# A decoder layer on 8 cores: projections spread over more attention batches, casts between the projection groups

## The edit

The six casts of the input weights that are not needed for the first groups become steps (`wc`) between the K and V groups of slot 0. The row of biases of the modulation gets a second buffer. The steps of slots 2 to 7 are woven slot by slot into batches 5 to 27, 28 to 67, 68 to 115, 116 to 153, 154 to 187 and 188 to 221, and the feed-forward network into batches 222 to 543. In a batch with causal masks the mask matmuls of both pairs stand ahead of the scores of both. At the end, the mixed rows of the last slot are loaded earlier without the last head's part, which VectorE writes straight into the tile, and the output projection and first normalisation of the last slot move ahead by one group of the down-projection or more.

```diff
@@ -116,10 +116,10 @@
         out += two("k", j, 1, h) + x_steps(j, 0, 2 * h, 2 * h + 2)
     out += [("kst", j, 1)]
     for h in range(4):
-        out += two("k", j, 0, h) + zn1[h:h + 1]
+        out += two("k", j, 0, h) + zn1[h:h + 1] + ([("wc", 4 + h)] if j == 0 else [])
     out += [("kst", j, 0)]
     for tb in range(4):
-        out += two("v", j, 1, tb) + zn2[tb:tb + 1]
+        out += two("v", j, 1, tb) + zn2[tb:tb + 1] + ([("wc", 8 + tb)] if j == 0 and tb < 2 else [])
     out += [("vst", j, 1)]
     for tb in range(4):
         out += two("v", j, 0, tb) + (x_steps(j + 1, 1, 2 * tb, 2 * tb + 2) if j + 1 < NSLOT else [])
@@ -255,7 +255,9 @@
     mods = [s for i in range(2, 6) for s in mod_steps(i)]
     rest = spread(rest, casts[2:], 5)
     rest = spread(rest, mods, 3)
-    order += weave(attention(5, 136), rest + [("tr1",)])
+    cuts = [rest.index(("k", j, 1, 0, 0)) for j in range(2, NSLOT)] + [len(rest)]
+    for k, (n0, n1) in enumerate(((5, 28), (28, 68), (68, 116), (116, 154), (154, 188), (188, 222))):
+        order += weave(attention(n0, n1), rest[0 if k == 0 else cuts[k]:cuts[k + 1]] + ([("tr1",)] if k == 5 else []))
     zn1, zn2, sg = z_tail(NSLOT - 1)
     a0 = stage_a(0)
     fill = zn1 + [("pad",)] * 6 + zn2 + a0 + [("ml", 1)] + sg[:2]
@@ -265,12 +267,12 @@
         fill += stage_gu(j)
         if j + 1 < NSLOT - 1:
             fill += stage_a(j + 1) + stage_dt(j)
-    order += weave(attention(136, len(BATCHES)), fill)
+    order += weave(attention(222, len(BATCHES)), fill)
     last = NSLOT - 1
     d = [down(last - 1, g) for g in range(8)]
-    order += [("tail",)] + d[0] + [("epb", last, 3, 1), ("epc", last, 3, 1), ("epd", last, 3, 1)] + d[1]
-    order += [("ep2", last, 3, 1), ("fin", last, 3), ("mst", last, 3), ("ml", last)] + d[2] + d[3] + stage_a(last) + d[4]
-    order += [("ln1b", last, 0), ("ln1b", last, 1)] + d[5] + [("ln1b", last, 2), ("ln1b", last, 3)]
+    order += [("tail",), ("ml", last)] + d[0] + [("epb", last, 3, 1), ("epc", last, 3, 1), ("epd", last, 3, 1)] + d[1]
+    order += [("ep2", last, 3, 1)] + d[2] + [("fin", last, 3)] + stage_a(last) + d[3] + [("ln1b", last, 0), ("ln1b", last, 1)]
+    order += d[4] + [("ln1b", last, 2), ("ln1b", last, 3)] + d[5]
     order += down_and_t(last - 1) + stage_gu(last)
     for g in range(8):
         order += down(last, g)
@@ -446,7 +448,7 @@
         Kst = [b16(73728 + 4096 * t, 2048).rearrange("p (h n) -> p h n", h=4) for t in range(2)]
         Vst = [b16(81920 + 4160 * t, 2080).rearrange("p (h k e) -> p h k e", h=4, k=4) for t in range(2)]
         Qst = b16(90240, 2048).rearrange("p (h n) -> p h n", h=4)
-        brow = f32(94336, 1024)
+        brow = [f32(94336, 1024), f32(143488, 1024)]
         wch = [f32(98432 + 4096 * i, 1024) for i in range(4)]
         gv = [f32(114816 + 2048 * t, 512) for t in range(4)]
         vn = b16(123008, 2048).rearrange("p (t n) -> p t n", t=4)
@@ -489,7 +491,7 @@
         all_rdy = sem("all_rdy")
         lam_sum, lam_exp, lam_rdy, silu_c = sem("lam_sum"), sem("lam_exp"), sem("lam_rdy"), sem("silu_c")
         wch_ld = [sem("wch_ld%d" % b) for b in range(4)]
-        brow_ld, mod_used, mod_acc, fold_rdy = sem("brow_ld"), sem("mod_used"), sem("mod_acc"), sem("fold_rdy")
+        brow_ld, mod_used, mod_acc, fold_rdy = [sem("brow_ld%d" % i) for i in range(2)], sem("mod_used"), sem("mod_acc"), sem("fold_rdy")
         f_mm, fev_a, fev_d = sem("f_mm"), sem("fev_a"), sem("fev_d")
         x_ld = [sem("x_ld%d" % k) for k in range(8)]
         x_mod = sem("x_mod")
@@ -594,7 +596,8 @@
 
             for q in range(4):
                 chunk_load(q)
-            e.dma_start(out=brow[0:1, :], in_=b_ada[0:1, 0:1024]).then_inc(brow_ld, 16)
+            for i in range(2):
+                e.dma_start(out=brow[i][0:1, :], in_=b_ada[0:1, PARTS[i] * 1024:PARTS[i] * 1024 + 1024]).then_inc(brow_ld[i], 16)
             n_mst = 0
             ends = {}
             for i, t in enumerate(TILES):
@@ -612,9 +615,10 @@
                             x_load(0, kc)
                         wi_load(2)
                         wi_load(3)
-                    if step[2] == 0 and step[1] > 0:
-                        e.wait_ge(mod_acc, step[1])
-                        e.dma_start(out=brow[0:1, :], in_=b_ada[0:1, PARTS[step[1]] * 1024:PARTS[step[1]] * 1024 + 1024]).then_inc(brow_ld, 16)
+                    i = step[1]
+                    if step[2] == 0 and i > 1:
+                        e.wait_ge(mod_acc, i - 1)
+                        e.dma_start(out=brow[i % 2][0:1, :], in_=b_ada[0:1, PARTS[i] * 1024:PARTS[i] * 1024 + 1024]).then_inc(brow_ld[i % 2], 16)
                 elif kind == "x":
                     j, t, kc = step[1:]
                     tau = 2 * j + 1 - t
@@ -684,9 +688,10 @@
                 elif kind == "ml":
                     j = step[1]
                     group_done(e, ("a", j - 1, 3, 1))
+                    nh = 3 if j == NSLOT - 1 else 4
                     for b in range(2):
-                        e.wait_ge(mst_d[b], 32 * (j + 1))
-                    e.dma_start(out=mixT[:, 0:4, :], in_=mixs[j, :, 0:4, :]).then_inc(mix_ld, 16)
+                        e.wait_ge(mst_d[b], 32 * j + 16 * ((nh + 1 - b) // 2))
+                    e.dma_start(out=mixT[:, 0:nh, :], in_=mixs[j, :, 0:nh, :]).then_inc(mix_ld, 16)
                     e.wait_ge(gost_d, 16 * (j + 1))
                     e.dma_start(out=mixT[:, 4:8, :], in_=mixs[j, :, 4:8, :]).then_inc(mix_ld, 16)
                 elif kind == "yst":
@@ -716,23 +721,28 @@
                     e.wait_ge(kr_ld[r], 16 * (en // NR + 1))
                 if n == FIRST[j]:
                     e.wait_ge(q_ld[j % 2], 16 * (j // 2 + 1))
+                masks = [[(t,) + seen(n, 2 * pair + t) for t in range(2)] for pair in range(2)]
+                masks = [[x for x in pair if x[2] is not None] for pair in masks]
                 for pair in range(2):
                     g = 2 * n + pair
-                    after(e, p_rdy, g - 1)
-                    edges = [(t,) + seen(n, 2 * pair + t) for t in range(2)]
-                    masks = [(t, tb, mask) for t, tb, mask in edges if mask is not None]
-                    bank = [ps[2 * (g % 2) + m] for m in range(2)]
+                    if masks[pair]:
+                        after(e, p_rdy, g - 1)
                     for m in range(2):
-                        for t, tb, mask in masks:
+                        for t, tb, mask in masks[pair]:
                             c = t * 256 + tb * 128
-                            e.matmul(out=bank[m][:, c:c + 128], lhsT=identb[:, :], rhs=mask[:, :], start=t == masks[0][0], stop=False,
-                                     skip_group_check=True)
+                            e.matmul(out=ps[2 * (g % 2) + m][:, c:c + 128], lhsT=identb[:, :], rhs=mask[:, :],
+                                     start=t == masks[pair][0][0], stop=False, skip_group_check=True)
+                for pair in range(2):
+                    g = 2 * n + pair
+                    if not masks[pair]:
+                        after(e, p_rdy, g - 1)
                     for t in range(2):
                         kt = (starts[pair] + t) % 8
                         for m in range(2):
-                            ins = e.matmul(out=bank[m][:, t * 256:t * 256 + 256], lhsT=Kr[r][64 * m:64 * m + 64, kt * 128:kt * 128 + 128],
+                            ins = e.matmul(out=ps[2 * (g % 2) + m][:, t * 256:t * 256 + 256],
+                                           lhsT=Kr[r][64 * m:64 * m + 64, kt * 128:kt * 128 + 128],
                                            rhs=QT[j % 2][64 * m:64 * m + 64, h, half * 256:half * 256 + 256],
-                                           start=(t == 0 and not masks), stop=True, skip_group_check=True)
+                                           start=(t == 0 and not masks[pair]), stop=True, skip_group_check=True)
                     ins.then_inc(s_rdy, 1)
 
             def values(n):
@@ -847,6 +857,8 @@
                         tile_loaded(e, "wo", j, dh)
                         if dh == 0:
                             e.wait_ge(mix_ld, 32 * (j + 1))
+                            if j == NSLOT - 1:
+                                evacuated(e, ("fin", j, 3))
                     for c in range(4 * half, 4 * half + 4):
                         ins = e.matmul(out=bk, lhsT=mixT[:, c, tb * 128:(tb + 1) * 128], rhs=tile_of("wo", j, dh)[:, c, :],
                                        start=(c == 0), stop=(c == 7))
@@ -892,10 +904,14 @@
         def act_program(e):
             e.wait_ge(ld_ccol, 16)
             e.activation(out=cact, in_=cact, func=AF.Silu).then_inc(silu_c, 1)
-            for s in range(10):
+
+            def wi_cast(s):
                 e.wait_ge(wst_ld[s % 2], 16 * (s // 2 + 1))
                 e.activation(out=W[WI_ORDER[s // 2]][:, 4 * (s % 2):4 * (s % 2) + 4, :], in_=wst[s % 2].rearrange("p (k n) -> p k n", k=4),
```

(13 more changed lines are left out.)

## What the kernel has to compute

```python
mod = silu(c) @ w_ada + b_ada                       # (B, 6D), D = 1024
sh1, sc1, g1, sh2, sc2, g2 = jnp.split(mod, 6, axis=-1)
h = modulate(x, sh1, sc1)                           # x * (1 + scale) + shift
q, k, v_a, z = split(h @ w_in)                      # 512 | 512 | 512 | 1024
a = diff_attention(q, k, v_a, lam)                  # causal, 4 heads, 2 softmax maps of 64, values of 128:
                                                    # (softmax(q1 k1^T / 8) - lam * softmax(q2 k2^T / 8)) v
a = rms_norm(a, subln_g) * (1.0 - lam_init)
u, vs = split(gelu(z))                              # spatial gating in chunks of 128 tokens, 4 groups
g_out = u * (tril(w_s) @ layer_norm(vs) + b_s)
x = layer_norm(ALPHA * x + (1.0 + g1) * (concat(a, g_out) @ w_out))
h = modulate(x, sh2, sc2)
f = (silu(h @ w_gate) * (h @ w_up)) @ w_down        # 1024 -> 2816 -> 1024
x = layer_norm(ALPHA * x + (1.0 + g2) * f)
```

## Where the time went without the edit

| | before |
|---|---|
| median of 3 runs | 2640.45 us (2635.7 to 2640.95) |
| the profiled execution | 2641.09 us |
| its span on the slowest core | 2639.5 us |
| TensorE matmuls busy | 2403.4 us, 91% of the span |
| VectorE busy | 1301.6 us, 49% |
| ScalarE busy | 1290.8 us, 49% |
| GpSimd busy | 526.5 us, 20% |
| share of TensorE in the chain that ended last | 75% |

### Its profile

How to read it: one execution, slowest core, us unless ns; L and a number is a source line. 1 busy time by engine, 2 the same in 40 slices (tenths; PEclk the granted TensorE clock), 3 DMA queues, 4 the chain that set the end, 5 groups by cost and what they waited for, 6 DMA issues and landing times.

```text
span 2639.5 us, 56450 instructions; the slowest of 8 cores (2629.1 to 2639.5 us)
## 1 busy us (share of the span) xinstructions
PE 2403.4 (91%) x20428; PEld 1339.8 (51%) x20428; DVE 1301.6 (49%) x2634; ACT 1290.8 (49%) x1453; POOL 526.5 (20%) x392
## 2 busy tenths in 40 slices
PE   2588899999998899999999999999999999999896
PEld 1244455555554555555555555555555555555442
DVE  4265775674576445345445434444433344343564
ACT  1224455555555555555555545555555555554010
POOL 0021230221222130014005100500320050033054
PEclk9799999999999899999999999999999999999898
DMA  8857889979646545345553655554464455445342
GB/s 242 232 164 158 186 192 207 228 177 221 170 133 218 203 146 171 131 170 187 173 175 130 217 163 176 172 187 158 158 215 157 156 176 186 154 155 181 123 167 83
DMA packets 179925, 461.74 MB, mean 175 GB/s; under 512 B 17478, under 2 KB 55110, under 8 KB 159948
## 3 DMA queue, kind: packets, MB, share of 16 engines
q1 hardware_dynamic: 103052, 303.44, 36.0%
q10 hardware_dynamic: 73728, 135.30, 17.1%
q0 software_dynamic: 2880, 19.40, 5.8%
HBM read 431.20 MB, written 65.67 MB: 188 GB/s over the span
## 4 chain that ended last, share of the span: by engine, by line
PE 75%; DVE 10%; issue 5%; DMA 4%; ACT 3%; POOL 1%; SPq 1%; ACTq 1%; DVEq 0%; POOLq 0%
PE pst L870 22%; PE pst L751 16%; PE pst L881 11%; PE pst L733 9%; PE pst L851 3%; PE pst L803 3%; PE pst L810 2%; PE pst L817 2%; PE pst L831 2%; ACT PT L923 2%; PE pst L824 2%; DMA Kr<-KTs 1%; DMA R<-w_ada 1%; PE pst L858 1%; DMA R<-w_in 1%
## 5 line engine op out<-in xcount | busy, mean ns | idle before, releaser
L923 ACT ACTIVATE PT<-pst 128x1024 bf16<-128x1024 f32 x1088 | 1053.5, 1024 | 685.4 <-PE pst L733 683.6
L870 PE MATMUL pst<-R 128*128 128x512 bf16 x2816 | 652.1, 380 | 27.2 <-DVE R L1195 14.5
L751 PE MATMUL pst<-Vr,PT 128*128 128x129 bf16 x8448 | 581.1, 221 | 4.8 <-DVE Ocp L1119 4.3
L751 PEld LDWEIGHTS pst<-Vr,PT 128*128 128x128 bf16 x8448 | 486.3, 98 | 121.0 <-issue 120.6
L870 PEld LDWEIGHTS pst<-R 128*128 128x128 bf16 x2816 | 264.8, 98 | 311.9 <-issue 41.4
L733 PE MATMUL pst<-QT,Kr 64*128 64x256 bf16 x4352 | 354.3, 274 | 18.9 <-ACT PT L923 17.9
L881 PE MATMUL pst<-R 128*128 128x512 bf16 x1408 | 327.3, 382 | 2.5 <-DVE R L1203 2.0
L733 PEld LDWEIGHTS pst<-QT,Kr 64*128 64x128 bf16 x4352 | 161.6, 94 | 237.9 <-issue 211.6
L1195 DVE SCALAR_TENSOR_TENSOR R<-R,pst 128x512 f32<-128x512 f32 x176 | 120.9, 687 | 324.2 <-ACT R L982 324.0
L982 ACT ACTIVATE R<-pst 128x512 f32<-128x512 f32 x176 | 105.3, 598 | 240.9 <-PE pst L870 235.2
L1203 DVE SCALAR_TENSOR_TENSOR R<-R,pst 128x512 bf16<-128x512 f32 x176 | 121.0, 688 | 201.2 <-PE pst L870 199.5
(11 more groups left out here) (109 smaller groups left out, 2075.5 us busy)
## 6 DMA issues: line engine op xcount, KB each, us to landing
Vr<-Vs ACTq DMA_DIRECT2D x256, 260.0 KB, 5.2
Kr<-KTs ACTq DMA_DIRECT2D x256, 256.0 KB, 4.4
R<-wg_b SPq DMA_DIRECT2D x40, 1024.0 KB, 7.5
R<-wu_b SPq DMA_DIRECT2D x40, 1024.0 KB, 7.9
R<-xT SPq DMA_DIRECT2D x128, 256.0 KB, 11.6
R<-wd_b SPq DMA_DIRECT2D x32, 1024.0 KB, 8.1
R<-w_ada SPq DMA_DIRECT2D x48, 512.0 KB, 10.2
R<-wo_b SPq DMA_DIRECT2D x16, 1024.0 KB, 8.2
```

The costliest lines, as they stand in the source:

```text
L751: ins = e.matmul(out=Oacc(m, tb), lhsT=PT[n % 2][:, pair, m, t, tb * 128:(tb + 1) * 128], rhs=Vr[r][:, (starts[pair] + t) % 8, 0:129], sta ...
L870: ins = e.matmul(out=bk, lhsT=tile_of(wk, j, fg)[:, kc, fl * 128:(fl + 1) * 128], rhs=hT2[:, kc, :], start=(kc == 0), stop=(kc == 7))
L923: e.activation(out=dst, in_=src, func=AF.Exp, scale=0.125).then_inc(p_rdy, 1)
```

## Measured

New time over old: 1.0067, so slower.

The changed kernel takes 2655.06 us (median of 4 runs, 2652.37 to 2659.75), beside 2639.01 us before: the ratio is 1.0067, with a 95% interval of 1.0052 to 1.0082. It is 16 us slower, where 34 us less were forecast.

What follows compares the result with a forecast made beforehand. The prediction took TensorE to bound the kernel almost everywhere, so gains had to come from its idle time. Casts 17, bias rows 1, projections 9, masks 1 and end 6 us sum to 34 us: 2640 - 34 = 2606 us, range 2588 to 2622 us.

Steps and rivals of the forecast that it cites:

- the gain of 9 us net from thinning the projections: 264 to 792 us: spacing the groups cuts TensorE's waits for evacuations into two banks; 9 us net of about 26 us excess.
- The premise: TensorE bounds the kernel almost everywhere: Between 1320 and 1584 us TensorE is busy 255.4 of 264 us, ScalarE 144.1; gains must come from TensorE's idle time.
- The casts between the groups, with 17 us kept: At the start: banks come free earlier, second value half ends near 102 instead of 121.6 us; 17 of 19.6 us kept.
- The 6 us at the end: At the end: waits of 5.4 us for normalised rows and 2.7 us for attention rows mostly go; 6 us.
- The 1 us of the masks: In batches with causal masks: putting the masks first gives some 1 us.
- The way to the other side: Denser feed-forward weave makes each group wait for VectorE, adding 40 us over some 1600 us: 2646 us; chance of slower 0.03.
- a gain of 24 us at start and end: Start and end: 17 us from the casts, 1 us from the second row of biases, 6 us at the end.
- a weave term: Thinning the projections, with fewer batches left to space the feed-forward network: 9 us net gained.
- the 25 us forecast for them: Everything but the weave: casts 17 us, bias rows 1 us, masks 1 us, end 6 us.

## Looking back

### Why the prediction was wrong

**The main cause.** The new weave spreads the projections thinly between the attention batches, and the kernel's weave function deals out 8 units of this filler ahead of time at the end of every run of batches (4 units are 4 matmuls of 512 columns). Where a batch gets some 4 units, such a lump crowds the two banks that all filler shares, and the batches behind it get nothing: 57 of the batches 28 to 221 have no group of filler, where 33 had none before. The new weave alone, in the kernel before, took 2661.5 and 2663.0 us, 0.86% more. With the old weave put back in the changed kernel it took 2628.7 to 2633.2 us, 0.32% less than before. And without the advance of 8 units the new weave cost nothing on the mean of the cores (2607.2 us, the old weave 2608.1 us), where with the advance it cost 20 us (2643.7 and 2623.4 us). So it is not the thinner projections and the denser feed-forward part, taken together, as both are there without the advance too, but thin filler dealt out in lumps.

The trace shows both sides of a lump. In the changed kernel, batches 28 to 221, 26.5 of 28.8 us of TensorE's waits for the exponentials stand behind a batch without filler, and 13.8 of 17.2 us of its waits for evacuations of filler at the end of a run, where the lump falls. The second side decides between the weaves. Dropping the advance took 12.6 us off the waits for the exponentials in the new weave and 22.0 us in the old; but the waits for evacuations fell by 14.4 us in the new and rose by 9.7 us in the old, where the ordinary batches, those with 5 to 8 units of filler, then wait for a bank (33.5 us of such waits with the advance, 45.5 us without it).

**The step that failed: the gain of 9 us net from thinning the projections.** The prediction took TensorE's idle time there as waits for evacuations into two banks, which spacing would shrink, and looked at the mean filler per batch. Instead of 9 us gained, the new weave alone cost 23 us. The mechanism exists, but it was not the only one: between batches 5 and 543 the new weave alone took these waits from 86.8 to 77.9 us, which is 9 us, and against them stood three costs that the sum hadn't. The waits for the exponentials rose from 20.0 to 27.2 us, the waits for loads, mostly of the rings of K and V, from 1.5 to 12.2 us, and the clock took 5 us more (18.3 to 23.5 us of busy time lost at 1.2 GHz). These make 23 us; with 6 us of small waits and other busy time on top and the 9 us off, they are the 20.2 us by which the stretch grew. The first of them could be read before: in 264 to 1056 us of the kernel before, the largest entry of TensorE's waits is for the exponentials (us in total, times, longest):

```profile
PE pst L733 <- ACT PT L923: 12.4, 31, 1.3
```

The lumps are not all of this step's failure either. Without the advance the waits for evacuations are 64.1 us in the new weave and 95.3 us in the old, 31 us less; but those for the exponentials are 19.6 and 6.1 us, those for loads 13.7 and 1.2 us, which takes back 26 of the 31 us, and on the mean of the cores the new weave is better by 0.9 us only.

**The premise: TensorE bounds the kernel almost everywhere, as ScalarE is busy only 144.1 of 264 us.** True of the average, wrong of a batch without filler. There ScalarE does 5 exponentials in 4.72 us, one in 1.02 us and then one per 0.925 us, and a batch needs two, 1.85 us; TensorE's own work in it is 0.61 us of scores and 0.86 to 1.08 us of values. So it waits: 0.52 us, and then 0.32 us, in two such batches in a row at 545 and 547 us. The Trainium skill, "ScalarE: Activation LUTs", section "What ACT_TABLE_LOAD costs", gives 186 ns + 0.833 ns per element for an activation with immediate scale and bias and an overlap of about 93 ns back to back: as an estimate 1039 ns for 1024 elements and 946 ns each in a row. This case's trace has 1022 ns and 925 ns, within 3%. The share of busy time was read for the whole stretch; what bounds must be read in the thinnest batch.

**The casts between the groups, with 17 us kept.** The mechanism was right and showed at once: the wait of 26.2 us for the K evacuation was gone, the second value half ended at 96.4 us instead of 121.6 us on the slowest cores of the two profiled executions, against a forecast of 102 us. But only 5.7 us were left at the first batch (162.2 instead of 167.9 us, mean of cores). The next link of the chain took most of it back. VectorE's row of steps, core 2 of the changed kernel (DVE), and TensorE's (PE) tell it:

```profile
83.28 0.69 DVE L1095 CAST R<-pst 128x512 bf16<-128x512 f32 x1 [1.10 <-PE pst L820]
113.00 1.15 DVE L1080 TENSOR_SCALAR R<-R,cols 128x512 bf16<-128x512 f32 x2 [29.03 <-DMA R<-xT]
114.06 0.68 DVE L1095 CAST R<-pst 128x512 bf16<-128x512 f32 x1
```

```profile
103.92 1.89 PE L834 MATMUL pst<-R 128*128 128x512 bf16 x8
114.89 7.01 PE L834 MATMUL pst<-R 128*128 128x512 bf16 x24 [9.08 <-DVE R L1095]
121.74 8.56 PE L841 MATMUL pst<-R 128*128 128x512 bf16 x32
```

The steps that modulate x for slot 1 stand between the V evacuations of slot 0 in VectorE's order. The load of x lands at 113 us, so VectorE sits 29.03 us in front of it, the V banks behind it stay full, and TensorE waits 9.08 us for one. The load is issued from 98.9 us on, behind the same loads of the input weights that held the casts back. The estimate had looked at the casts alone. On this core a low clock took some more: 32 gating matmuls in 8.56 us, where before they took 7.07 us.

**The 6 us at the end.** Right in kind and near in size. The waits of 5.4 us for the normalised rows and of 2.7 us for the attention rows are gone, and from batch 543 to the end it takes 210.7 instead of 215.2 us, 4.5 us less. A wait of 3.4 us for a load of down-projection weights has come in their place:

```profile
PE pst L893 <- DMA R<-wd_b: 3.4, 1, 3.4
PE pst L893 <- DVE R L1225: 2.2, 2, 1.2
```

**The 1 us of the masks.** Their matmuls take 5 us less, counted to the start of the matmul behind (42.9 us with each pair's masks in front of its own scores again, 37.8 us in the changed kernel), but the waits for the exponentials are 5.6 us more with it (26.6 and 32.2 us). With the masks put back the kernel took 2654.1 to 2684.1 us; that leaves open whether anything of it reaches the end.

**The way to the other side.** The prediction named as its strongest rival that the denser feed-forward weave would make each group wait for VectorE, and gave 2646 us. The side was right and the reason was not. From batch 222 on the waits for evacuations rose from 31.8 to 46.4 us, but this stretch now holds the changeover to the feed-forward network, which stood ahead of it before; over both parts, batches 5 to 543, they fell from 86.8 to 78.5 us. The chances, 0.94 for faster, rested on a gain of 24 us at start and end of which 10 us came, and on a weave term whose sign was taken from an average.

**What stays open.** The waits of 12 to 14 us for loads come with the new weave, with the advance and without it. They fit batches that follow each other faster, with K and V stored later, but no run changed the rings alone. The wider spread of the cores, which turns 9 us on the mean into 16 us on the slowest, goes with the new weave: the cores lie 18 to 25 us apart in the four executions of the changed kernel, 19 and 21 us with the new weave alone and 25 to 46 us without the advance, but 9 to 19 us with the old weave put back. Why isn't shown. Nor were the casts, the bias rows and the end run alone: together with the masks they are worth 8 us on the slowest core, of the 25 us forecast for them.

### What to carry to other kernels

When filler is woven between short dependent batches, count the batches that get none, not the mean filler per batch. A constant that hands out filler ahead of need suits one density only: here half the density took the batches 28 to 221 without filler from 33 to 57, and the lump itself then held most of the waits for a bank. So try a new distribution together with that constant: here either weave gained by dropping it, 15 us the old and 36.5 us the new on the mean of the cores. The right total doesn't prove the reason: look in the trace which wait moved.

When one engine's in-order list holds both an evacuation and a step that waits for a load, removing another engine's wait only moves the stall to that load. Follow the chain one link further before a saved wait is put into the sum.

### What the runs showed of the hardware

TensorE's granted clock can stay low while it is well occupied. Stretches from 132 us on, core 2 after and then the slowest core before (busy us, clock, DMA share, GB/s):

```profile
132.00:198.00 66.00, 54.81 (x290) 25.20 (x290) 44.16 (x120) 15.30 (x19) 16.32 (x15) 0.75 0.57 151
198.00:264.00 66.00, 58.12 (x401) 31.81 (x401) 35.22 (x108) 28.22 (x34) 6.98 (x10) 0.76 0.67 144
```

```profile
132.00:198.00 66.00, 55.63 (x329) 26.76 (x328) 41.72 (x114) 19.06 (x26) 16.38 (x15) 0.95 0.59 164
198.00:264.00 66.00, 54.94 (x437) 29.89 (x435) 38.71 (x116) 30.26 (x36) 7.46 (x10) 0.95 0.73 159
```

TensorE is busy 55 to 58 of 66 us in all four rows, but the first two have a clock of 0.75 and 0.76. Of the other six cores of the same execution none fell below 0.89 in 132 to 264 us; cores 2 and 3, side by side on a die, did (0.76 each). Between 122 and 283 us these two have a granted clock of 0.81 in place of full speed, beside pieces at half speed such as all cores have. Core 2 reached batch 5 at 199 us and core 1 at 190 us, 7 of these 9 us up to batch 0.

The same showed on cores 0 to 3 with the masks put back in front of their own scores, and on cores 0 and 1 with the old weave and no advance, there late, from 1187 to 1348 us. Of that execution, core 0 and then core 2 on the same die:

```profile
1190.00:1345.00 155.00, 153.11 (x1189) 84.39 (x1187) 55.40 (x108) 71.36 (x78) 7.79 (x9) 0.81 0.53 158
1190.00:1345.00 155.00, 151.11 (x1387) 88.88 (x1405) 64.00 (x124) 85.61 (x94) 11.88 (x12) 1.00 0.58 186
```

Core 0 starts 1189 matmuls and core 2 starts 1387. It is a matter of the execution and not of the edit: core 2 of the changed kernel has a mean clock of 0.969 over the whole profiled execution, and 0.979 to 0.982 in its three others. So a single profiled core is a poor witness for a loss of 10 us; means over cores and the timed runs are better.
